# Low halves of the weights: an adding DMA onto a negated high half, in place of a GpSimd subtraction

### Which function is being tuned?

```
def swiglu(h, w_gate, w_up, w_down):
    return (jax.nn.silu(h @ w_gate) * (h @ w_up)) @ w_down
...
    # first block, for l in range(2)
        h = h + 0.5 * swiglu(rmsnorm(h, ffn1_norm[l]), ...)
        u = rmsnorm(h, mix_norm[l])
        # l == 0: h + pool_mixer(u);  l == 1: h + mla_attention(u, shared keys and values)
        h = h + 0.5 * swiglu(rmsnorm(h, ffn2_norm[l]), ...)
...
    # second block
        proj = rms_norm(x, mix_norm_g) @ w_in        # q, k, v, two convolution branches, gates
        y_a = stick_breaking_attention(q, k, v) @ w_attn_out
        y_b = silu(layer_norm(causal_depthwise_conv(cf_val * sigmoid(cf_gate)))) @ w_conf_out   # 31 taps
        y_c = (sc_bg * causal_depthwise_conv(sc_cg * sc_x)) @ w_sc_out                          # 3 taps
        x = x + (g0 * y_a + g1 * y_b + g2 * y_c) @ w_o
        x = x + (silu(gt) * up) @ w_ffn_out
```

### Which lines change?

ScalarE now makes two passes over each raw unit: the rounded copy into `wH`, and `Copy` with scale -1 into `wL`. GpSimd then issues a DMA that adds `raw` onto `wL`, in place of its subtraction. The one semaphore `lo_done` becomes four, one a slot, which the DMA raises by 16; SyncE and TensorE wait on these. GpSimd's loops are written out; its two convolution taps now stand behind each issue.

```
--- before.py
+++ after.py
@@ -381,7 +381,7 @@
 
         raw_in = [sem(f"raw_in{s}") for s in range(RING)]
         h_done = sem("hi_done")
-        l_done = sem("lo_done")
+        l_in = [sem(f"lo_in{s}") for s in range(RING)]
         pe_done = sem("pe_done")
         dve_done = sem("dve_done")
         act_done = sem("act_done")
@@ -416,7 +416,7 @@
             def load(u, src, i=0):
 
                 if u >= RING or not isinstance(i, int):
-                    sp.wait_ge(l_done, u - RING + 1 + RING * i)
+                    sp.wait_ge(l_in[u % RING], RAW_AT[u] - 16 + 16 * i)
                 n = src.shape[1] * src.shape[2]
                 sp.dma_start(raw[:, u % RING, 0:n].rearrange("p (a b) -> p a b", a=src.shape[1]),
                              src).then_inc(raw_in[u % RING], 16)
@@ -509,8 +509,7 @@
             def lo(u, i=0):
                 s = u % RING
                 pool.wait_ge(h_done, u + 1 + RING * i)
-                nc.gpsimd.tensor_tensor(wL[:, s, :], raw[:, s, :], f32(wH[:, s, :]),
-                                        ALU.subtract).then_inc(l_done, 1)
+                nc.gpsimd.dma_start(wL[:, s, :], raw[:, s, :], accum_op=ALU.add).then_inc(l_in[s], 16)
 
             def taps(a, b):
 
@@ -528,26 +527,16 @@
                         nc.gpsimd.tensor_tensor(conv[:, 0, :], tapped, conv[:, 0, :],
                                                 ALU.add).then_inc(taps_done, 1)
 
-            u = POOL_FROM // RING * RING
-            with pool.Fori(0, u // RING) as i:
-                for s in range(RING):
-                    lo(s, i)
-            while u < POOL_FROM:
-                lo(u)
-                u += 1
+            u = POOL_FROM
+            for v in range(POOL_FROM):
+                lo(v)
             n = 0
             while n < CONV:
                 lo(u)
                 taps(n, min(n + POOL_PACE, CONV))
                 n, u = n + POOL_PACE, u + 1
-            while u % RING:
-                lo(u)
-                u += 1
-            with pool.Fori(0, (NUNITS - u) // RING) as i:
-                for s in range(RING):
-                    lo(u + s, i)
-            for u in range(NUNITS // RING * RING, NUNITS):
-                lo(u)
+            for v in range(u, NUNITS):
+                lo(v)
 
 
         @block.tensor
@@ -591,7 +580,7 @@
                 return ins
 
             def weights(u, i=0):
-                pe.wait_ge(l_done, u + 1 + RING * i)
+                pe.wait_ge(l_in[u % RING], RAW_AT[u] + 16 * i)
 
             def xs(k, T):
                 return xH[:, k, 0:T], xL[:, k, 0:T]
@@ -1062,7 +1051,8 @@
                 if name:
                     on_pe(name, ix)
                 act.wait_ge(raw_in[u % RING], RAW_AT[u] + 16 * i)
-                nc.scalar.activation(wH[:, u % RING, :], raw[:, u % RING, :], ACT.Copy)\
+                nc.scalar.activation(wH[:, u % RING, :], raw[:, u % RING, :], ACT.Copy)
+                nc.scalar.activation(wL[:, u % RING, :], raw[:, u % RING, :], ACT.Copy, scale=-1.0)\
                     .then_inc(h_done, 1)
 
             def after(stage, j, name):
```

### What does the profiler show before the change?

The page is one execution under the profiler, slowest core; times in us unless marked ns, Lnnn a source line. Parts: engine busy times, 40 slices in busy tenths (PEclk is TensorE's granted clock), DMA queues, the critical chain, the costliest instruction groups (busy, mean ns, idle before and its releaser), DMA issues.

```text
span 2683.7 us, 42923 instructions
## 1 busy us (share of the span) xinstructions
PE 2632.4 (98%) x17756; PEld 2411.6 (90%) x17756; DVE 977.2 (36%) x1237; ACT 867.4 (32%) x1221; POOL 1134.5 (42%) x490
## 2 busy tenths in 40 slices
PE   8999999999999999999999999999979999999999
PEld 8999999999999999999699999976756788888887
DVE  5211235222228212226552222252997424422122
ACT  4222234222224222235542222333534423322221
POOL 4434333334434434444034343432677444444442
PEclk9999999999999999999999999999989999999999
DMA  5232222323233222332022323222112232332322
GB/s 166 86 94 88 93 88 72 94 87 95 87 99 95 86 93 88 91 90 87 9 71 86 94 87 94 88 81 62 55 40 63 87 94 94 95 94 86 102 94 71
DMA packets 197160, 229.74 MB, mean 86 GB/s; under 512 B 7072, under 2 KB 165408, under 8 KB 197040
## 3 DMA queue, kind: packets, MB, share of 16 engines
q1 hardware_dynamic: 197040, 227.99, 27.4%
HBM read 225.87 MB, written 2.10 MB: 85 GB/s over the span
## 4 chain that ended last, share of the span: by engine, by line
PE 89%; DVE 9%; issue 2%; ACT 1%; POOL 0%; DVEq 0%; POOLq 0%; ACTq 0%
PE ps L588 83%; DVE conv L1756 3%; PE ps L945 1%; DVE xL L1399 1%; PE ps L851 1%; PE ps L838 1%; DVE rl L1809 0%; PE ps L713 0%; DVE spls L1800 0%; PE ps L606 0%; PE ps L692 0%; PE ps L913 0%; POOL wL L512 0%; DVE m L1782 0%; PE ps L798 0%
## 5 line engine op out<-in xcount | busy, mean ns | idle before, releaser
L512 POOL TENSOR_TENSOR wL<-raw,wH 128x1024 fp32r<-128x1024 f32 x425 | 1035.1, 2439 | 1521.8 <-ACT wH L1065 1521.6
L1065 ACT ACTIVATE wH<-raw 128x1024 fp32r<-128x1024 f32 x425 | 447.2, 1059 | 1499.2 <-PE ps L588 1469.3
L588 PE MATMUL ps<-xH,wH 128*128 128x264 f32 (+1 forms) x3680 | 900.2, 309 | 10.7 <-DVE xL L1399 9.7
L588 PE MATMUL ps<-xH,wL 128*128 128x264 f32 (+1 forms) x3680 | 896.9, 308 | 0.0
L588 PE MATMUL ps<-xL,wH 128*128 128x264 f32 (+1 forms) x3680 | 896.1, 308 | 0.0
L588 PEld LDWEIGHTS ps<-xH,wH 128*128 128x128 f32 x3680 | 599.4, 189 | 53.5 <-POOL wL L512 10.9
L588 PEld LDWEIGHTS ps<-xH,wL 128*128 128x128 f32 x3680 | 597.2, 189 | 32.8
L588 PEld LDWEIGHTS ps<-xL,wH 128*128 128x128 f32 x3680 | 595.0, 188 | 35.3 <-issue 2.6
L588 PE MATMUL ps<-aH,wL 128*128 128x264 f32 (+1 forms) x1584 | 356.6, 298 | 0.0
L588 PE MATMUL ps<-aL,wH 128*128 128x264 f32 (+1 forms) x1584 | 355.0, 296 | 0.0
L588 PE MATMUL ps<-aH,wH 128*128 128x264 f32 (+1 forms) x1584 | 354.8, 296 | 0.0
(11 more groups left out here) (266 smaller groups left out, 1803.8 us busy)
## 6 DMA issues: line engine op xcount, KB each, us to landing
raw<-in_ffn_w_gate SPq DMA_DIRECT2D x88, 512.0 KB, 3.6
raw<-in_ffn_w_up SPq DMA_DIRECT2D x88, 512.0 KB, 3.6
raw<-in_ffn_w_down SPq DMA_DIRECT2D x88, 512.0 KB, 3.6
raw<-in_w_in SPq DMA_DIRECT2D x56, 512.0 KB, 3.6
raw<-in_w_ffn_in SPq DMA_DIRECT2D x44, 512.0 KB, 3.5
raw<-in_w_ffn_out SPq DMA_DIRECT2D x22, 512.0 KB, 3.6
raw<-in_w_o SPq DMA_DIRECT2D x12, 512.0 KB, 3.4
h<-in_tokens SPq DMA_DIRECT2D x4, 528.0 KB, 6.6
```

The lines of the kernel that those rows point to most:

```text
L512: nc.gpsimd.tensor_tensor(wL[:, s, :], raw[:, s, :], f32(wH[:, s, :]), ALU.subtract).then_inc(l_done, 1)
L588: ins = nc.tensor.matmul(ps[:, 2 * s + c, 0:b - a], lhs, r[:, a:b], start=start and n == 0, stop=stop and n == 2, skip_group_check=True)
L1065: nc.scalar.activation(wH[:, u % RING, :], raw[:, u % RING, :], ACT.Copy)\
```

### How fast was the old version?

| | |
|---|---|
| Time, median of 3 runs | 2683.92 us |
| Profiled execution: its span | 2683.7 us |
| TensorE matmul busy | 2632.4 us (98%) |
| VectorE busy | 977.2 us (36%) |
| ScalarE busy | 867.4 us (32%) |
| GpSimd busy | 1134.5 us (42%) |
| Share of the 16 DMA engines' span taken by the loads | 27.4% |
| Chain that ended last | PE 89%, DVE 9%, issue 2%, ACT 1% |

### Faster or slower?

The kernel needs nearly the same time, 0.33% less.

| | before | after |
|---|---|---|
| Time, median of 9 runs each | 2684.73 us | 2676.33 us |
| Ratio, 95% interval | | 0.9967 [0.9958, 0.9977] |
| Profiled span | 2683.7 us | 2675.2 us |
| TensorE / VectorE busy | 2632.4 / 977.2 us | 2628.5 / 798.8 us |
| ScalarE / GpSimd busy | 867.4 / 1134.5 us | 1265.7 / 464.4 us |

A forecast was written before the change was run, and what follows sets the result against it. TensorE, busy for 98% of the span, was taken to set the time, with gains coming through VectorE. The terms summed as 2684 - 20 + 7 = 2671 us, with a range of 2652 to 2750 us.

The forecast's parts named there:

- Convolution stretch: Attention and convolutions: VectorE is the limit, TensorE idle for 19.4 us; freeing VectorE from GpSimd's subtractions gains 12 us.
- The xL pieces of the dkv stage: VectorE's six xL pieces, 12.82 us beside subtractions, would need about 5; 5 us gained, as ScalarE's passes take some back.
- Start: Kernel's launch: the first weight unit comes about 3 us later.
- Other stage ends: Stage ends outside the convolution stretch: 3 us gained through VectorE, about 4 us lost to ScalarE's added passes.
- The adds themselves: All units: 2.1 us on ScalarE plus an add landing in 7.2 us, 9.3 us, should hide behind TensorE's work.
- The way to slower: DMA engines become the limit: adds at three times a load, 6.9 us a unit, about 2940 us; slower overall 0.34.

### Why was the prediction right in direction and where it missed?

The forecast was 2671 us (13 us faster); the kernel took 2676.33 us, 8.4 us faster (ratio 0.9967). That the total came out within 5.3 us is partly luck: no term came out as forecast, and the errors largely cancelled. The main cause of the measured gain is what it named: GpSimd's subtractions no longer block VectorE in the stretch of attention and convolutions, where TensorE waits behind VectorE. That stretch went from 224.9 to 208.1 us. With the change made for the 20 weight units of this stretch alone the kernel took 2666.6 us. With 19 of those subtractions merely cut to an eighth of their columns in the kernel before (the other low halves are left out), and no DMA and no second pass, it took 2664.38 us. With an idle subtraction of the old size put behind each of the 20 DMA issues in the changed kernel it took 2716.27 us, and with idle ones of half the size 2698.07 us.

Step by step:

- **Convolution stretch, expected 12 us gained, measured 16.8.** The mechanism was right and the term too small. 13.7 us of it are TensorE's waits behind VectorE, which fell from 25.4 to 11.7 us. The prediction put the subtractions at somewhat over a third of GpSimd's time there; between 1890 and 2030 us they took 30.9 us, 29% of its 107.5 busy us and 22% of the window, so the 12 us were not sized from the rows. VectorE's conv pieces last 0.75 us undisturbed and lasted up to 2.96 us beside a subtraction; after the change 1.83 us at most, beside one of GpSimd's own taps. The Trainium skill, page "SBUF — State Buffer", section "SBUF: two separate sides", says that a VectorE instruction with two inputs in SBUF and a GpSimd instruction that reads SBUF take a shared port pair in turn, each for its whole length. By that rule, longer GpSimd instructions hold VectorE longer: the traces agree in this, with a longest conv piece of 3.38 us beside 1.57 us subtractions and of 4.48 us beside 2.67 us ones. But both are 1.1 us more than a subtraction and an undisturbed piece together; these pieces began at the DMA issue in front of the subtraction, and what the 1.1 us are stays open. Pieces that read PSUM, spls, kept a median of 0.48 us in all of these kernels.
- **The xL pieces of the dkv stage, expected 5 us gained, measured 2.5 lost.** The dkv stage is the stretch of projections around 818 to 850 us, and xL are the low halves that VectorE writes there. This step failed by a misreading: "TensorE waited up to 9.5 us for xL" was put beside six pieces slowed at 822 us, but that wait is the kernel's launch, in the first 10 us. At 815 to 860 us TensorE was busy for 44.8 of 45 us before the change, so there was nothing to gain; after it, 42.5 us. The pieces did get fast (12.82 us for six became 1.45 for two), and TensorE had not waited for them. The 2.5 us are no noise: from the start of TensorE's second long run to that of its third, three kernels with neither adds nor a second pass there took 405.4 us, the kernel before with the second pass alone 406.6 us, and four with both 408.0 to 408.1 us. In the changed kernel TensorE waited 0.9 us for an add and 1.6 us for nothing that the profile shows, and from 835 to 845 us the DMA engines were busy all the time (share 1.05, before 0.32).
- **Start, expected 3 us, measured 8.0.** TensorE's first products began at 17.6 us, not 9.5. The first add was issued at 7.9 us and landed 9.6 us later, against a median of 5.7, while the DMA engines were busy with the first loads too: for 92% of the first 24 us. The second ScalarE pass is 1.0 us of the 8.0: added alone to the kernel before, it moved the first products to 10.5 us. (It moved the first long run of TensorE by 2.1 us.) With the first four units subtracted the kernel took 2670.89 us, 5.4 us less.
- **Other stage ends, expected 3 us gained and 4 lost to ScalarE.** Between the first and the second long run of TensorE 3.2 us were gained; from the third to the convolution stretch 1.0 us was lost. This near-zero hides larger terms. ScalarE's second pass alone, added to the kernel before, cost 14.8 us (2699.24 us), where 4 was forecast at stage ends; only some 2 of the 14.8 us fall at the start. This is the step that was most wrong. The forecast counted only waits; in the profiles TensorE's idle time grew by 7.7 us, and its busy time grew by another 8.2 us for the same matmuls, at a granted clock of 0.991 in place of 0.995. In that kernel 11.7 us were lost between the first long run and the stretch (from +2.1 to +13.8 us), in the changed kernel 0.3 us (from +8.0 to +8.3). If the parts add up, the difference, 11.4 us, is what the rest of the change gave there, VectorE's freedom from the subtractions less the price of the adds; these two were not measured apart.
- **The adds themselves, expected to hide: they did, except at the start and in the dkv stage.** After the start TensorE waited for one twice, 1.1 us in all. A landing of 7.2 us was estimated, 5.7 was the median. The way to slower, adds at three times a load's DMA time, did not come: an add took 1.7 times a load's (2.96 against 1.75 us of the 16 engines), so both need 4.7 us of the 6.3 us per unit. The Trainium skill, page "Collectives: The Full Stack", section "The bandwidth ceiling: the fold count and why AG ≠ RS ≠ AR", says of a ring between cores that its step with an add (ReduceScatter) has half the rate of the step that copies, since the add reads two sources. Carried over to this kernel, as an estimate, an add would take twice a load's time. The trace has 1.7 times, but the two differ in more than the add: the loads come from HBM in packets of 1.2 KB on average (227.99 MB in 197040), the adds stay in SBUF with 3.6 KB (222.85 MB in 61200).

The terms as measured: -16.8 + 8.0 - 3.2 + 2.5 + 1.0 = -8.5 us, the difference of the two profiled spans. Single profiles differ by some 3 us in parts that an edit does not touch: the kernel with adds in one stretch alone was 2.9 us early at the start of that stretch, at a granted clock of 0.99 where the kernel before had 0.97 (1740 to 1870 us). So the terms of 3.2 and 1.0 us are no surer than that; the 2.5 us of the dkv stage came back in every kernel with adds there.

### What carries over to other kernels?

When GpSimd streams beside VectorE, look for the stretch in which the engine that sets the time waits behind VectorE: there, taking work off GpSimd pays, and here 20 of 425 units held the whole gain. A wait summed over the kernel has a place in time; find it before pairing it with slow instructions seen elsewhere. A DMA in place of an engine's instruction was cheap in the long runs (3072 matmuls took 374.01 us with the adds and without) and dear where loads already filled the DMA engines, above all at the launch (8.0 us, some 1 to 2 of them ScalarE's). A short pass added to an in-order engine is priced at the ends of stages, and not by the engine's share of busy time.

### What did the runs show of the hardware that was not expected?

- A DMA that adds 512 KB of float32 from SBUF onto SBUF took 2.96 us of the 16 DMA engines, 1.7 times a load of the same size, and landed 5.7 us after its issue; GpSimd was busy 0.86 us for each issue, and in the feed-forward layers TensorE lost nothing to them (374.01 us for 3072 matmuls in both kernels).
- A ScalarE pass of 1.04 us for each of 425 units, on an engine that had been busy for a third of the time, cost 14.8 us over the kernel, none of it within TensorE's long runs. Where the second block begins, eight passes stood in a row in the chain of waits. About half of the cost was TensorE's own busy time, 8.2 us more at a granted clock of 0.991 in place of 0.995.
- A wait of TensorE goes on costing after it has ended: 20 idle subtractions on GpSimd (53.7 us in all) cost 39.9 us, and in their stretch TensorE's busy time for the same matmuls grew by 9.6 us, with the granted clock at 0.50 to 0.53 between 1960 and 1970 us.
